# A hybrid diffusion step on eight cores: own tokens as a block of the grid, and mixers on five short pieces

## The diff under test

A core owns a block of 4 rows by 32 columns of the grid. It is still 128 latent tokens, and the context tokens stay. The keys that such a block needs lie in 11 rows by 40 columns: 440, padded with 8 masked ones to 448 (`LK`). The mixers see the own tokens as five pieces of 32 (four rows of the block and the context tokens), each with 16 tokens on either side: `MT` = 5 x 64 = 320. The 128 edge tokens of the four rows are put in front of the keys in the input, so that `T` is still 832 tokens, of which the keys and values are made from the last 704 (`TK`).

What follows from it in the code: key and value matmuls have 352 columns; keys with the cached ones are 704, in 6 blocks of 128; the mixer products are three matmuls of 320 columns that add up in one bank, so that no halves are summed; ScalarE takes the sigmoid straight from that bank; VectorE's products write the own tokens and the edges into their places with two instructions; the maximum over the window is one instruction; the convolution, LayerNorm and the pooling's end work on 160 tokens (read as five runs of 32 out of rows of 64), the pooling sums on 320. Some buffers lie elsewhere in memory. The bias table and the order of the output are changed to fit.

The diff, cut to its core (`HALF` to `HALF_T`, `MI` to `NO` and 7 to `PB` are replaced in further places of the same kind):

```diff
-LK = WIN * GW
-T = LK + CTX
-OL, OC = OWN_ROWS * GW, CTX // CORES
+QR, QC = 4, GW // 2
+WR, WC = QR + KH - 1, QC + KW // 2
+OL, OC = QR * QC, CTX // CORES
 NO = OL + OC
-OWN = LK - OL
 EDGE = 16
-HALF = T // 2
-ML = OL + 2 * EDGE
-MT = ML + OC + 2 * EDGE
-MI = MT - 2 * EDGE
+EX = QR * 2 * EDGE
+LK = (WR * WC + 63) // 64 * 64
+TK = LK + CTX
+T = EX + TK
+OWN = EX + LK - OL
+HALF, HALF_T = T // 2, TK // 2
+SEGMENTS, SW = QR + 1, QC + 2 * EDGE
+MT = SEGMENTS * SW
+GATHER = ((0, NO, OWN), (NO, NO + EX, 0), (NO + EX, MT - EDGE, T - EDGE), (MT - EDGE, MT, EX + LK + OC))
+PB = (QK + P - 1) // P
...
+segments = lambda a: a.rearrange("p (s w) -> p s w", s=SEGMENTS)
+inside = lambda a, at=EDGE: segments(a)[:, :, at:at + QC]
+def own_and_edges(a):
+    return inside(a), a.rearrange("p (s q w) -> p s q w", s=SEGMENTS, w=EDGE)[:, :, 0:4:3, :]
+def made(bank):
+    return segments(ps[:, bank, 0:NO]), ps[:, bank, NO:MT].rearrange("p (s q w) -> p s q w", s=SEGMENTS, w=EDGE)
...
 # kv_steps
-    m = mm(ps[:, bank + c, 0:HALF], w, X[:, a, k, c * HALF:(c + 1) * HALF],
+    m = mm(ps[:, bank + c, 0:HALF_T], w, X[:, a, k, EX + c * HALF_T:EX + (c + 1) * HALF_T],
 # v_turn
-    for n in range(4):
-        nc.tensor.transpose(ps[:, bank, tile(n)], v_rows[:, tile(n)], ident[:, :])
-    for n, first in enumerate((LK - 64, LK, LK + P)):
+    for n, first in enumerate((0, P, 2 * P, LK - 64)):
+        nc.tensor.transpose(ps[:, bank, tile(n)], v_rows[:, first:first + P], ident[:, :])
+    for n, first in enumerate((LK, LK + P)):
 # mixer_unit
-    mm(out[:, 0:2 * MT].rearrange("p (a n) -> p a n", a=2), wh, xm[:, k, :, :], start=(k == 0), stop=False)
+    for a in range(2):
+        mm(out[:, 0:MT], wh, xm[:, k, a, :], start=(k == 0 and a == 0), stop=False)
     m = mm(out[:, 0:MT], wl, xm[:, k, 0, :], start=False, stop=(k == KD - 1))
 # scores
-    mm(ps[:, 0, :], q[:, h, :], K[:, i, 0:512], start=first, stop=last)
-    m = mm(ps[:, 1, 0:QK - 512], q[:, h, :], K[:, i, 512:QK], start=first, stop=last)
+    mm(ps[:, 0, 0:LK], q[:, h, :], K[:, i, 0:LK], start=first, stop=last)
+    m = mm(ps[:, 1, 0:PAST], q[:, h, :], K[:, i, LK:QK], start=first, stop=last)
 # turn, values
-    for n in range(7):
+    for n in range(PB):
-    for b in range(7):
+    for b in range(PB):
 # glu_sigmoid (ScalarE)
-    act.wait_ge(mix_summed, 2 * t + 3)
-    nc.scalar.activation(glu_sig[:, t, :], glu_sig[:, t, :], ACT.Sigmoid).then_inc(glu_sig_ready, 1)
+    act.wait_ge(*done(AT["glu_gate", t, 0]))
+    nc.scalar.activation(glu_sig[:, t, :], ps[:, MIXER_BANK["glu_gate", t], 0:MT], ACT.Sigmoid).then_inc(glu_sig_ready, 1)
...
-    if UNITS[u][0] == "glu":
+    if UNITS[u][0] == "glu_gate":
         glu_sigmoid(UNITS[u][1])
 # glu (VectorE; pool_input likewise, with the mask)
-    mixer_sum(mix_rows[:, t, :], "glu", t)
-    dve.wait_ge(mix_summed, 2 * t + 4)
+    dve.wait_ge(*done(AT["glu", t, 0]))
     dve.wait_ge(glu_sig_ready, t + 1)
-    for a, b, to in MIX_ORDER:
-        m = nc.vector.tensor_tensor(conv_in[:, t, to:to + b - a], mix_rows[:, t, a:b], glu_sig[:, t, a:b], ALU.mult)
-    m.then_inc(glu_ready, 1)
+    own, edges = own_and_edges(conv_in[:, t, :])
+    own_made, edges_made = made(MIXER_BANK["glu", t])
+    sig = glu_sig[:, t, :]
+    nc.vector.tensor_tensor(own, own_made, segments(sig[:, 0:NO]), ALU.mult)
+    nc.vector.tensor_tensor(edges, edges_made, sig[:, NO:MT].rearrange(...), ALU.mult).then_inc(glu_ready, 1)
 # maximum
-    nc.vector.tensor_tensor_reduce(in_rows(p[:, 0:512]), in_rows(ps[:, 0, :]), table[:, 0:8, :], ...)
-    nc.vector.tensor_tensor_reduce(in_rows(p[:, 512:LK]), in_rows(ps[:, 1, 0:LK - 512]), table[:, 8:WIN, :], ...)
-    nc.vector.tensor_reduce(st[:, 2:3], ps[:, 1, LK - 512:QK - 512], AX, ALU.max).then_inc(max_step, 1)
+    nc.vector.tensor_tensor_reduce(p[:, 0:LK], ps[:, 0, 0:LK], bias[:, h % 2, :], 1.0, -3.0e38, ALU.add, ALU.max, st[:, 0:1])
+    nc.vector.tensor_reduce(st[:, 1:2], ps[:, 1, 0:PAST], AX, ALU.max).then_inc(max_step, 1)
 # conv_tap (VectorE), tap (GpSimd)
-    w, rows, acc = col("w_dw", CONV_K + j), conv_in[:, 1, at:at + MI], (conv if j % 2 == 0 else tapped)[:, 1, :]
+    w, rows, acc = col("w_dw", CONV_K + j), inside(conv_in[:, 1, :], at), segments((conv if j % 2 == 0 else tapped)[:, 1, :])
-    w, rows = col("w_dw", j), conv_in[:, 0, at:at + MI]
+    w, rows = col("w_dw", j), inside(conv_in[:, 0, :], at)
...
-    nc.gpsimd.tensor_scalar(buf, rows, w, 0.0, ALU.mult, ALU.add).then_inc(conv_step, 1)
+    nc.gpsimd.tensor_scalar(segments(buf), rows, w, 0.0, ALU.mult, ALU.add).then_inc(conv_step, 1)
 # the gather into xm (GpSimd)
-for a, b, first in ((0, EDGE + NO, OWN - EDGE), (EDGE + NO, NO + 2 * EDGE, 0), ...):
+for a, b, first in GATHER:
     for part_ in range(2):
         m = nc.gpsimd.tensor_copy(xm[:, :, part_, a:b], X[:, part_, :, first:first + b - a].bitcast(F32))
```

## What the kernel has to compute

```
h = rmsnorm(x) * (1 + scale1) + shift1;  u = h @ w_in
q, k, v, p_in, c_in, g_in = split(u)
A: latent: 8 heads of 64; a token at row r, column c attends to 8 rows by 16 columns around it
   (row_start = clip(r - 4, 0, 8), col_start = clip(c - 8, 0, 48)), with a learned bias,
   and to 256 cached context keys, in one softmax.   context: attends to the context
B: mean over windows of 2, 4, 8, 16 tokens (four channel groups), minus the token, times w_pool
C: a * sigmoid(g), depthwise convolution over 31 tokens, LayerNorm, silu
merged = sum of sigmoid gates * (A @ w_oa, B @ w_ob, C @ w_oc);  x += gate1 * (merged @ w_out)
x += gate2 * SwiGLU(rmsnorm(x) * (1 + scale2) + shift2);  y = rmsnorm(x)
```

## Baseline

| | |
|---|---|
| median of 3 runs | 444.37 us (443.3 to 445.31) |
| profiled execution, its own time | 445.74 us |
| its span on the slowest core (core 3) | 443.9 us |
| spans of the eight cores | 435.7 to 443.9 us |
| busy share of that span | TensorE 91%, VectorE 68%, ScalarE 50%, GpSimd 29% |
| weights and inputs read from memory | 98.18 MB, 223 GB/s over the span |

### Profiler output for the unedited kernel

The page is one execution under the profiler, slowest core; times in us unless marked ns, Lnnn a source line. Parts: engine busy times, 40 slices in busy tenths (PEclk is TensorE's granted clock), DMA queues, the critical chain, the costliest instruction groups (busy, mean ns, idle before and its releaser), DMA issues.

```text
span 443.9 us, 7412 instructions; the slowest of 8 cores (435.7 to 443.9 us)
## 1 busy us (share of the span) xinstructions
PE 402.5 (91%) x2832; PEld 366.4 (83%) x2832; DVE 303.1 (68%) x555; ACT 220.2 (50%) x387; POOL 128.7 (29%) x164
## 2 busy tenths in 40 slices
PE   0566999999999999888899998979999999999993
PEld 0214676788899999788799997959999999999992
DVE  0487361312226999989987579987988888868763
ACT  4417052312225764474565826656666656665530
POOL 0000012000002019999910001733544544522210
PEclk9995999999999999999989999979999999999998
DMA  7989779976985859554432599756678778769001
GB/s 186 330 241 311 229 256 325 293 240 232 257 278 168 227 198 295 169 192 170 163 106 92 170 355 332 282 225 233 248 279 251 257 258 252 266 218 306 10 0 59
DMA packets 32130, 99.44 MB, mean 224 GB/s; under 512 B 4576, under 2 KB 7776, under 8 KB 32096
## 3 DMA queue, kind: packets, MB, share of 16 engines
q1 hardware_dynamic: 30944, 96.62, 66.7%
q10 hardware_dynamic: 1152, 2.36, 1.6%
HBM read 98.18 MB, written 0.79 MB: 223 GB/s over the span
## 4 chain that ended last, share of the span: by engine, by line
PE 69%; DVE 16%; DMA 6%; ACT 5%; issue 3%; SPq 0%; DVEq 0%; ACTq 0%
PE ps L407 24%; PE ps L456 16%; PE ps L408 10%; DVE w_lo L1028 5%; PE ps L425 5%; DMA w_raw<-weights_dram 4%; PE ps L519 3%; PE ps L635 3%; DMA x<-xT_dram 2%; ACT w_hi L774 2%; PE ps L442 2%; PE ps L433 1%; PE ps L520 1%; PE ps L651 1%; DVE conv_tap L1180 1%
## 5 line engine op out<-in xcount | busy, mean ns | idle before, releaser
L1028 DVE TENSOR_TENSOR w_lo<-w_raw,w_hi 128x1024 fp32r<-128x1024 f32 x85 | 105.9, 1252 | 25.2 <-ACT w_hi L774 25.0
L774 ACT ACTIVATE w_hi<-w_raw 128x1024 fp32r<-128x1024 f32 x85 | 88.5, 1055 | 33.6 <-PE ps L408 21.0
L407 PE MATMUL ps<-h_hi_lo,w_hi 128*128 128x320 f32 x352 | 93.6, 353 | 2.7 <-DVE h_hi_lo L1366 2.7
L408 PE MATMUL ps<-h_hi_lo,w_lo 128*128 128x160 f32 x352 | 84.2, 239 | 0.0
L407 PEld LDWEIGHTS ps<-h_hi_lo,w_hi 128*128 128x128 f32 x352 | 67.9, 193 | 3.5 <-issue 3.5
L408 PEld LDWEIGHTS ps<-h_hi_lo,w_lo 128*128 128x128 f32 x352 | 69.0, 196 | 0.0
L456 PE MATMUL ps<-x_hi_lo,w_hi 128*128 128x416 f32 x256 | 61.8, 364 | 3.0 <-DVE x_hi_lo L1055 3.0
L519 PE MATMUL ps<-x_mixers_hi_lo,w_hi 128*128 128x320 f32 x224 | 61.1, 355 | 0.0
L456 PEld LDWEIGHTS ps<-x_hi_lo,w_hi 128*128 128x128 f32 x256 | 48.4, 194 | 8.0 <-issue 6.8
L520 PE MATMUL ps<-x_mixers_hi_lo,w_lo 128*128 128x160 f32 x224 | 53.2, 238 | 0.0
L407 PE MATMUL ps<-hidden_hi_lo,w_hi 128*128 128x320 f32 x176 | 46.2, 348 | 0.0
(11 more groups left out here) (190 smaller groups left out, 664.7 us busy)
## 6 DMA issues: line engine op xcount, KB each, us to landing
w_raw<-weights_dram SPq DMA_DIRECT2D x137, 512.0 KB, 5.6
w_raw_late<-weights_dram SPq DMA_DIRECT2D x35, 512.0 KB, 4.8
x<-xT_dram SPq DMA_DIRECT2D x4, 832.0 KB, 11.6
bias<-rpb_dram ACTq DMA_DIRECT2D x8, 288.0 KB, 3.6
x_own<-xT_dram SPq DMA_DIRECT2D x1, 640.0 KB, 7.1
yT_dram<-x_normed SPq DMA_DIRECT2D x4, 160.0 KB, 2.1
past_k<-past_kT_dram SPq DMA_DIRECT2D x1, 512.0 KB, 9.2
v<-past_v_dram SPq DMA_DIRECT2D x2, 128.0 KB, 5.6
```

Source lines behind the costliest of these rows:

```text
L407: mm(out[:, 0:2 * NO], wh, rows[:, 0:2 * NO], start=first, stop=False)
L408: return mm(out[:, 0:NO], wl, rows[:, 0:NO], start=False, stop=last)
L774: nc.scalar.activation(hi[:, slot(u), :], raw_of(u), ACT.Copy).then_inc(hi_ready, 1)
L1028: nc.vector.tensor_tensor(lo[:, slot(u), :], raw_of(u), hi[:, slot(u), :].bitcast(F32), ALU.subtract).then_inc(lo_ready, 1)
```

## Forecast, written ahead of the run

TensorE, full in nearly all stretches from 39.5 to 264 us, was taken as the bound. Terms of -10.7, -0.4, +1.2, +6.4, -1.3, -2.7 and -0.7 sum to -8.2 us: 444.37 to 436.2, range 431.5 to 441.5.

## Measured

Faster: a run takes 1.5% less time than it did.

The changed kernel took 437.43 us, the median of four runs (436.42 to 438.19), beside 443.84 of the kernel before (442.7 to 445.31) in the same set: a ratio of 0.985 (95% interval 0.981 to 0.989), 6.4 us less. The forecast was 436.2, with 431.5 to 441.5 around it. Some executions of the experiments took 455 to 475 us, with the cores of a die at a lower granted clock, and are left out of their medians.

The account below looks back on a forecast made before the run.

Parts of the forecast that it names:

- key and value products: 384 TensorE matmuls going from 416 to 352 columns, spacing 188 to 162 ns: 10.7 us less.
- value turns: Each of the four value turns loses one transpose of some 0.11 us: 0.4 us less.
- waits for weights: Up to 88 us, faster products make TensorE wait for late weight loads: 1.2 us given back.
- mixers: Six units of eight k-steps, each pair of 313 ns becoming three 320-column matmuls: 6.4 us more.
- hand-over to the heads: From last mixer matmul to first score maximum, without sums of halves and with fewer VectorE products: 1.3 us less.
- heads 1 to 7: Attention steps on VectorE, shorter maximum, exponential and taps: 0.4 us a step, seven steps, 2.7 us less.
- after the last head: Up to 250 us, shorter turns and value products and twelve matmuls going from 192 to 160 columns: 0.7 us less.
- The rule of columns and 15 ns: TensorE matmul spacing is columns / 2.4 GHz plus 15 ns, never under 129 ns.
- the bound of 4.6: Upper bound in us on lateness of weight loads: all TensorE saves up to 88 us waited for again.
- the first rival: Transfers take the gain: everything saved up to 88 us is waited for again, 3.4 us more, 439.6; chance 0.18.
- the 320 asked for: GB/s that weight transfers would need from 63.4 to 88 us, up from 292, thought available.
- What was set at nothing: GpSimd's larger gather, taps in runs of 32, own products, everything up to 39.5 and after 250 us: no cost.

Follow-up runs that it names:

- early4: Changed kernel with four more raw-weight buffers (ten instead of six) until the eighth modulation burst: 435.0 us, 0.9762 of the kernel before.
- before_mix320: Kernel before with its mixer pairs of 448 and 224 columns made three matmuls, nearly all of 320 columns: 451.7 us, ratio 1.0139.
- poolearly: Changed kernel with GpSimd's eight operations on the pool rows moved ahead of its 31 taps: 436.5 us, 0.9789 of the kernel before.
- contig: Changed kernel with both engines' depthwise taps on one piece of 160 columns instead of five of 32: 438.8 us, 0.9855 of the kernel before.
- before352: Kernel before with 368 of its 384 key and value matmuls cut from 416 to 352 columns: 437.7 us, ratio 0.9831.
- spread: Changed kernel, still six buffers, with the second modulation burst and all later ones moved one value product later: 445.8 us, 0.9993 of the kernel before.
- best: Changed kernel with both early4's four more buffers and poolearly's earlier pool rows: 432.3 us, 0.9703 of the kernel before.
- early1: Changed kernel with one more raw-weight buffer (seven instead of six) until the eighth modulation burst: 437.0 us, 0.9812 of the kernel before.
- after_again: Changed kernel without any edit, run again in the later set: 439.6 us, 0.9861 of the kernel before.

## Review

### Why the prediction was right, and where it was not

The terms, in us, against the two first profiled executions, as means over eight cores:

| term | forecast | measured |
|---|---|---|
| key and value products | -10.7 | -10.5 |
| value turns | -0.4 | -0.4 |
| waits for weights | +1.2 | +2.2; between the two cores that ended last +5.2 |
| mixers | +6.4 | +6.1 |
| hand-over to the heads | -1.3 | -1.1 |
| heads 1 to 7 | -2.7 | -2.7 |
| after the last head | -0.7 | -0.5; cores at full clock -0.8 |
| sum | -8.2 | -7.0 (before rounding) |

**The spacing** was right: 162 and 147 ns. The rule of columns and 15 ns holds for 352 columns, and the weight loads do not bind. They are still recorded long: in the key products of the changed kernel

```profile
L467 PEld LDWEIGHTS ps<-x_hi_lo,w_hi 128*128 128x128 f32 x32 | 5.3, 189 | 0.0
```

189 ns for a load, while a matmul follows every 162. Loads overlap what they stand beside, and their busy share said nothing here of the room that was left. The Trainium skill (Perfetto Trace Analysis, Identifying the Most-Contended Engine) judges the room by the rate of useful arithmetic and by that share; the share would have said no room here, and the measurement decides against it.

**The transfers** are the term that was mis-sized: 1.2 us were charged, and the waits grew by 2.2 as a mean and by 5.2 between the cores that set the end, 4.7 of it before 88 us, above the bound of 4.6. On core 0 the first rival came true, all that TensorE saved before 88 us was waited for again, and its 6.5 us are past the 4 us that the prediction named as its own refutation; 0.45 of them came after 88, where it expected none. The step that failed is "The stretch at 250 shows 339 with the transfer engines full, so that can be had". That stretch runs with ten buffers, the one before 88 with six. With six, the eight cores of the changed kernel reach 287 to 313 GB/s from 61 to 88 us and none the 320 asked for; early4 reaches 334 to 339 on every core from 37 to 61 us with ten. (The 320 itself holds if half of the 4.6 us is saved after 61; the prediction says two thirds, but 75 of the 145 matmuls lie there.)

The time of the profiled execution came out near the forecast all the same, 7.55 us less instead of 8.2, because the first key product of its slowest core began at 37.1 us and not at 39.5. That is chance of the start (35.7 to 39.5 over the cores of both kernels) and no part of the change: from that product to the end the two slowest cores differ by 5.2 us only. As a mean over the cores the sum is -7.0, and the medians give -6.4.

**The mixers** cost what was forecast: +6.1 by the trace, and before_mix320 is 6.2 us slower (4.8 to 7.6 by its interval), though its trace has 6.4 for the units and 1.0 of it back at the hand-over.

**The hand-over** (from the last mixer product to the first maximum) had the right size for the wrong reason: 1.0 of 1.1 us is the longer mixers' doing.

**The heads** gave the 0.4 us a step that was forecast, as the sum of two: as means over the cores the other six steps are up to 0.9 shorter, and the sixth is 0.4 longer. The meeting of VectorE and GpSimd there was not in the prediction, which has no term for the pooling sums. It is not new, but dearer: moving the sums away takes 2.1 us off the sixth and seventh step, and 1.4 in the kernel before. The sums run over 320 columns instead of 224 and take longer (1.33 and 1.24 us for the first two, where it was 1.09 and 0.92); that this is what made it dearer fits and is not shown by itself. poolearly prices the whole of it, with the clock that it costs, at 3.1 us.

**What was set at nothing** was nothing. For the pieces of 32 contig shows it; rows 10 could not, as both of its copies have eight runs. The gather

```profile
L1432 POOL CAST x_mixers_hi_lo<-x_hi_lo 128x1280 fp32r<-128x1280 f32 x2 | 2.5, 1257 | 0.1
L1432 POOL CAST x_mixers_hi_lo<-x_hi_lo 128x1024 fp32r<-128x1024 f32 x2 | 2.0, 1044 | 0.0
```

takes 5.5 us with its four small copies (1.0), and no one waits for it; GpSimd's last tap ends at 208.93. The parts also add up by runs: before352 gives -7.5, before_mix320 +6.2 and the whole change -6.2 (by the ratios of their set), so turns, hand-over, heads and the rest gave -4.9, where the forecast has -5.1. That is a coarse agreement, as each of the three is known to some 1.5 us and before_mix320 holds most of the hand-over too.

Left open: what spreads the start of the first key product over 4 us, what decides on which cores a load is late, and whether the bunches matter or only the number of buffers, which spread failed to part.

### What to carry to other kernels

A shorter stage asks its loads to come faster: a rate seen elsewhere in the trace counts only if as many buffers were under way there, so count buffers and how they come free before calling a transfer hidden. An engine off the path can still hold up its neighbour on the path: when its instructions grow, look at what the neighbour does in the same microseconds. And when an instruction is moved on one engine, read what is queued behind its result on the next one.

### What the runs showed of the hardware that was not expected

TensorE's granted clock has a level between the two. In best, core 3, with TensorE full and no hole ahead of it:

```profile
140.00:144.00 4.00, 4.00 (x28) 4.00 (x27) 3.69 (x14) 1.27 (x2) 0.00 (x0) 0.94 0.93 305
144.00:156.00 12.00, 12.00 (x76) 12.00 (x75) 5.72 (x7) 5.04 (x7) 10.30 (x9) 0.81 0.41 133
156.00:160.00 4.00, 4.00 (x28) 4.00 (x28) 1.78 (x3) 3.02 (x4) 0.04 (x1) 0.91 0.00 0
```

0.81 of 2.4 GHz for 12 us, which made the way to the first maximum 1.6 us longer (34.8 against 33.2). It appeared on the way from the first own product to the first maximum on six cores of best, on all of early1 and of spread (on core 0 of spread while GpSimd stood still), and on some cores of other runs; in neither profile of the changed kernel and not in early4 did any core take longer there. Later, behind the last head, the profile of every experiment has it on all eight cores, for 14 to 19 us that begin between 239 and 259 us, and the two first profiles have it on none. From the first output projection to the end after_again takes 194.2 us as a mean over the cores, and the first profile of the same kernel 192.5, so a part of the 2 us between the two sets may lie there. Cores 0 and 1, 2 and 3, and so on enter it within 0.3 us of each other, counted from each one's start. What calls it forth is not settled. The Trainium skill (TensorE: Matmul & The Clock Gate, Part 1) names a state of 13/16 of the full clock for a limit of current, which is 0.8125; the level agrees, but the whole die that it names does not for the mixers of best, where cores 4 and 5 had it and cores 6 and 7 of the same die had not.
